# Two trunk layers on one core: a fourth weight slot, adaLN bias outside TensorE, sums by token group, gate rows by DMA broadcast

**Profile.** One profiled execution on the slowest core, in us unless ns is written; L12 is line 12 of the kernel. 1 busy time (PEld: TensorE's weight loads), 2 busy tenths in 40 slices (PEclk: granted clock), 3 DMA queues, 4 the chain that ended last, 5 costly groups with the idle time before them and its releaser, 6 DMA issues.

```text
span 1621.1 us, 21397 instructions
## 1 busy us (share of the span) xinstructions
PE 1427.2 (88%) x8593; PEld 695.1 (43%) x8593; DVE 582.8 (36%) x1280; ACT 321.2 (20%) x602; POOL 72.9 (4%) x118
## 2 busy tenths in 40 slices
PE   4898998799988989999599987888899888998892
PEld 1334556434434444444244445464344444443431
DVE  1224434323423233333447135352333333333333
ACT  1101323111212112112210234121121112121111
POOL 2300000000000000000111033000000000000000
PEclk9999998999989999999889998899999999999997
DMA  9976965699999999999856400086999999998991
GB/s 342 327 283 226 344 227 213 261 406 420 390 394 386 404 410 421 390 403 420 322 177 194 137 33 13 1 337 258 422 420 373 401 409 384 422 421 359 421 399 72
DMA packets 104643, 512.26 MB, mean 316 GB/s; under 512 B 8773, under 2 KB 9968, under 8 KB 54496
## 3 DMA queue, kind: packets, MB, share of 16 engines
q1 hardware_dynamic: 99664, 497.55, 76.8%
q0 software_dynamic: 4880, 13.33, 2.5%
HBM read 505.50 MB, written 2.23 MB: 313 GB/s over the span
## 4 chain that ended last, share of the span: by engine, by line
PE 76%; DMA 15%; DVE 4%; issue 2%; SPq 2%; ACT 1%; DVEq 0%; POOL 0%; ACTq 0%
PE bank L981 25%; DMA big<-in_w_up_dram 13%; PE bank L617 11%; PE bank L1004 8%; PE bank L966 6%; PE bank L1013 6%; PE bank L607 4%; PE bank L627 3%; PE bank L819 2%; PE bank L924 2%; DMA big<-in_w_ada_dram 2%; SPq L446 2%; PE bank L630 1%; PE bank L931 1%; PE bank L758 1%
## 5 line engine op out<-in xcount | busy, mean ns | idle before, releaser
L981 PE MATMUL bank<-big 128*64 128x512 f32 (+2 forms) x2048 | 416.9, 646 | 80.9 <-DMA big<-in_w_up_dram 79.2
L981 PEld LDWEIGHTS bank<-big 128*64 128x64 f32 (+2 forms) x2048 | 136.3, 138 | 355.1 <-issue 355.1
L1004 PE MATMUL bank<-big 128*64 128x512 f32 (+2 forms) x1024 | 197.1, 597 | 1.0 <-DVE big L1673 1.0
L617 PE MATMUL bank<-big,hT 128*128 128x512 f32 (+1 forms) x416 | 175.1, 581 | 6.2 <-issue 5.6
L966 PEld LDWEIGHTS bank<-onehot,big 128*128 128x128 bf16 x2592 | 145.8, 98 | 42.6 <-issue 42.6
L966 PE MATMUL bank<-onehot,big 128*128 128x128 bf16 x2592 | 162.4, 219 | 0.0
L1013 PE MATMUL bank<-big,back 128*128 128x512 bf16 x648 | 148.7, 379 | 6.1 <-DVE big L1692 6.1
L1665 DVE TENSOR_TENSOR big<-big,bank 128x256 f32<-128x256 f32 x54 | 22.7, 421 | 356.8 <-ACT big L1245 356.8
L1251 ACT ACTIVATE big<-bank,sl 128x512 bf16<-128x512 f32 x108 | 74.2, 687 | 347.0 <-PE bank L1004 347.0
L1686 DVE SCALAR_TENSOR_TENSOR xn<-bank,sl,big 128x512 f32<-128x512 f32 x108 | 81.1, 751 | 141.8 <-ACT big L1251 141.8
L617 PEld LDWEIGHTS bank<-big,hT 128*128 128x128 f32 x416 | 79.4, 192 | 99.7 <-issue 97.4
(11 more groups left out here) (290 smaller groups left out, 1083.3 us busy)
## 6 DMA issues: line engine op xcount, KB each, us to landing
big<-in_w_gate_dram SPq DMA_DIRECT2D x128, 1024.0 KB, 10.8
big<-in_w_up_dram SPq DMA_DIRECT2D x128, 1024.0 KB, 12.9
big<-in_w_down_dram SPq DMA_DIRECT2D x128, 1024.0 KB, 13.5
big<-in_w_ada_dram SPq DMA_DIRECT2D x24, 2048.0 KB, 11.6
big<-in_w_in_rec_dram SPq DMA_DIRECT2D x8, 2048.0 KB, 11.0
big<-in_w_in_attn_dram SPq DMA_DIRECT2D x4, 2048.0 KB, 8.1
big<-in_w_out_attn_dram SPq DMA_DIRECT2D x2, 2048.0 KB, 10.5
big<-in_w_out_rec_dram SPq DMA_DIRECT2D x2, 2048.0 KB, 10.1
```

Source lines behind the costliest of these rows:

```text
L617: mm = pe.matmul(bk[:, 0:w.shape[2]], hT[:, c, g * P:(g + 1) * P], w[:, c, :], start=(c == 0), stop=(c == KC - 1))
L981: mm = pe.matmul(gub[r, :], hg[:, b, c, r], gu_slot[(n0 + q) % U][:, :, c, :], start=(c == 0), stop=(c == KC - 1))
L1004: mm = pe.matmul(yb[half][r, :], hsT[:, f, r], d_slot[(n0 + q) % U][:, f, half * 512:(half + 1) * 512], start=(f == 0), stop=(f == 1))
```

**Starting point.**

- median of 3 runs: 1623.13 us (1622.0 to 1625.53)
- profiled execution: 1622.87 us, span 1621.1 us
- TensorE matmul busy: 1427.2 us (88%)
- VectorE / ScalarE / GpSimd busy: 582.8 / 321.2 / 72.9 us
- mean granted TensorE clock: 0.944
- DMA: 512.26 MB, mean 316 GB/s
- chain that ended last, by engine: TensorE 76%, DMA 15%, VectorE 4%, issue 2%, SyncE's queue 2%

**Reference program.**

```python
def adaln(cvec, w, b):
    m = jax.nn.silu(cvec) @ w + b
    return jnp.split(m[:, None, :], N_MOD, axis=-1)
...
def modulate(h, shift, scale):
    return h * (1 + scale) + shift
...
# moe: sigmoid scores, top 8 of 64 experts for each token
        hb = jax.nn.silu(xb @ w_gate[e]) * (xb @ w_up[e])
...
# trunk, per sub-layer: x = x + gate * sublayer(modulate(rmsnorm(x, g), shift, scale))
```

**Patch.** Until the first adaLN tile of layer 1, weights go through four slots; the fourth lies in work space whose former tenants (filter weights and taps) move up. The jobs of MID are put in another order. The bias matmul of each adaLN tile is gone: for shift and scale rows the bias is added with the eviction's follow-up on VectorE (`bmod`), for layer 0's gate rows at their eviction (`brow`), for layer 1's kept rows at theirs (`bkeep`, on VectorE and no more on ScalarE). Rope moves from behind MID to behind adaLN tile 11. The first adaLN tile of layer 1 comes ahead of attention's first unit. The level masks of the recurrence are loaded as bytes and no longer copied. Layer 1's kept rows are written to DRAM by GpSimd's queue and read back as broadcasts into `gates`. Behind each expert loop the overflow test comes first, and the sums of one token group release that group's norm. The slot mask `back` is computed ahead of the loop's subtractions. The final norm's weights are loaded earlier, and the outputs are stored by SyncE's queue.

```diff
...
     return (place, np.concatenate(list(out.values()), axis=1).astype(np.float32),
-            np.concatenate(masks, axis=1).astype(np.float32))
+            np.concatenate(masks, axis=1).astype(np.uint8))
...
     PRE = [("ada", 0), ("ada", 1), ("mod", 0), ("ada", 2), ("ada", 3), ("mod", 1)]
-    MID = [("filt", 0), ("in", 0), ("ada", 4), ("ada", 5)] + [("gate", i) for i in range(4)]
-    MID += [("filt", 1), ("in", 1), ("ada", 6), ("ada", 7), ("mod", 2)]
-    MID += [("filt", 2), ("in", 2), ("ada", 8), ("ada", 9), ("mod", 3), ("filtw", 0), ("filtw", 1)]
-    MID += [("in", 3), ("ada", 10), ("ada", 11)] + [("gate", i) for i in range(4, 8)]
-    MID += [("spec", 0), ("spec", 1), ("spec", 2), ("nab", 0), ("nab", 1), ("in", 4)]
+    MID = [("in", 0), ("filt", 0), ("ada", 4), ("ada", 5), ("in", 1)] + [("gate", i) for i in range(4)]
+    MID += [("filt", 1), ("ada", 6), ("ada", 7), ("in", 2), ("mod", 2), ("filt", 2), ("ada", 8), ("ada", 9)]
+    MID += [("in", 3), ("mod", 3), ("filtw", 0), ("filtw", 1), ("ada", 10), ("ada", 11), ("in", 4)]
+    MID += [("gate", i) for i in range(4, 8)] + [("nab", 0), ("nab", 1), ("spec", 0), ("spec", 1), ("spec", 2)]
...
     PAIRS = [("mod", 0), ("mod", 1), ("keep", 0), ("mod", 2), ("mod", 3), ("keep", 1)]
-    ATT = []
+    ATT = [("ada", 0)]
     for u in range(NU + 2):
...
         ATT += [("v", u - 2)] if 0 <= u - 2 else []
-        ATT += [PAIRS[u // 2 - 1]] if u % 2 == 0 and u >= 2 else []
-        ATT += [("ada", u)] if u < N_ADA else []
+        ATT += [PAIRS[u // 2]] if u % 2 == 1 and u < N_ADA else []
+        ATT += [("ada", u + 1)] if u + 1 < N_ADA else []
...
         gain = sb("gain", [P, 4, KC])
+        bmod = sb("bmod", [P, 2, 4, KC])
         wr = sb("wr", [P, KC, NE])
...
         spec = sb("spec", [P, 3, 512])
-        fact = wk[0:64, 1280:1792].rearrange("p (a n) -> p a n", a=4)
-        hfil = wk[:, 1792:2816].rearrange("p (a n) -> p a n", a=2)
-        hdif = wk[:, 2816:3328]
-        fw1 = wk[0:33, 3328:3392]
-        fw2, fw3 = wk[0:64, 3392:3456], wk[0:64, 3456:3520]
-        dsk = wk[0:1, 3520:4032]
-        fw4 = wk[0:64, 4032:5056]
+        fact = wk[0:64, 4096:4608].rearrange("p (a n) -> p a n", a=4)
+        hfil = wk[:, 4608:5632].rearrange("p (a n) -> p a n", a=2)
+        hdif = wk[:, 5632:6144]
+        fw1 = wk[0:33, 6144:6208]
+        fw2, fw3 = wk[0:64, 6208:6272], wk[0:64, 6272:6336]
+        fw4 = wk[0:64, 6336:7360]
+        dsk = proj[0:1, 1, 3328:3840]
...
+        n_pre = T["ada", 1, 0]
+        SLOT = [n % 4 for n in range(n_pre)] + [(n - n_pre + 1) % 3 for n in range(n_pre, len(order))]
+        USE = [SLOT[:n].count(SLOT[n]) for n in range(len(order))]
+        BEFORE = [max([m for m in range(n) if SLOT[m] == SLOT[n]], default=None) for n in range(len(order))]
         def slot(n):
-            return wring[:, n % 3, :].rearrange("p (c n) -> p c n", c=KC)[:, :, 0:order[n].shape[2]]
+            if SLOT[n] == 3:
+                return slot3[:, :, 0:order[n].shape[2]]
+            return wring[:, SLOT[n], :].rearrange("p (c n) -> p c n", c=KC)[:, :, 0:order[n].shape[2]]
...
-            eng.wait_ge(wt_in[n % 3], 16 * (n // 3 + 1))
+            eng.wait_ge(wt_in[SLOT[n]], 16 * (USE[n] + 1))
...
                 for n in range(a, b):
-                    if n >= 3 and n - 3 not in early:
-                        sp.wait_ge(mm_done, tile_job[n - 3] + 1)
-                    sp.dma_start(slot(n), order[n]).then_inc(wt_in[n % 3], 16)
+                    if BEFORE[n] is not None and BEFORE[n] not in early:
+                        sp.wait_ge(mm_done, tile_job[BEFORE[n]] + 1)
+                    sp.dma_start(slot(n), order[n]).then_inc(wt_in[SLOT[n]], 16)
                     if n == 0:
...
                         sp.dma_start(x[:, 1, :], A["x_sample"][0]).then_inc(x_in, 16)
-                    if n == 3:
+                    if n == 4:
                         sp.dma_start(cst[:, early_cst:], A["cst"][:, early_cst:]).then_inc(cst_in, 16)
...
                     load_tiles(T["in", 1, 0], T["in", 1, 3], early=range(T["in", 1, 0]))
-                    sp.wait_ge(x_ready, 1)
+                    sp.wait_ge(x_ready, 2)
+            for g, o in enumerate(("y_prompt", "y_sample")):
+                sp.wait_ge(xn_ready, 9 + g)
+                sp.dma_start(out[o][0], fin[:, g, :]).then_inc(y_out, 16)
...
             pool.memset(cT[:, :, :], 0.0).then_inc(c_ready, 1)
-            pool.memset(bias24, 0.0).then_inc(row_zero, 1)
-            pool.wait_ge(row_zero, 1)
-            pool.dma_start(bias24[0:2 * N_ADA, :], A["b_ada"].rearrange("l (i n) -> (l i) n", n=512)).then_inc(bada_in, 16)
+            pool.memset(bkeep, 0.0).then_inc(row_zero, 1)
             for i, (w, l) in enumerate([("norm_mix", 0), ("norm_mix", 1), ("norm_ffn", 0), ("norm_ffn", 1)]):
                 pool.dma_start(gain[:, i, :], A[w][l].rearrange("(p c) -> p c", c=KC)).then_inc(gain_in, 16)
+            for l in range(2):
+                for i, v in enumerate((0, 1, 3, 4)):
+                    pool.dma_start(bmod[:, l, i, :], A["b_ada"][l, v * D:(v + 1) * D].rearrange("(p c) -> p c", c=KC)).then_inc(gain_in, 16)
             pool.dma_start(fw1, A["filt_w1"][0]).then_inc(filt_in, 16)
...
             pool.wait_ge(mod_ready, 1)
-            pool.dma_start(lmf, A["lmask"]).then_inc(small_in, 16)
+            pool.dma_start(brow, row(A["b_ada"][0, 2 * D:3 * D], D)).then_inc(brow_in, 16)
+            pool.wait_ge(row_zero, 1)
+            for i, v in enumerate((2, 5)):
+                for half in range(2):
+                    r, c = 2 * ROWS * i + ROWS * half, v * D + half * 512
+                    pool.dma_start(bkeep[r:r + G, :], A["b_ada"][1, c:c + 512].unsqueeze(0).to_broadcast([G, 512])).then_inc(bkeep_in, 16)
+            pool.dma_start(lmask[:, :], A["lmask"]).then_inc(small_in, 16)
             pool.dma_start(sink[:, :], row(A["sink_a"][0], 8)).then_inc(small_in, 16)
...
             pool.dma_start(cv_b, A["cache_b_v"][0, 0].rearrange("t h d -> t (h d)")).then_inc(att_in, 16)
+            drained(pool, J["gate", 3, 0])
+            pool.dma_start(brow, row(A["b_ada"][0, 5 * D:6 * D], D)).then_inc(brow_in, 16)
             drained(pool, J["in", 4, 0] + 1)
...
                 pool.dma_start(out[o][0, 0].rearrange("t h d -> t (h d)"), proj[:, 0, lo:lo + n]).then_inc(kv_out, 16)
-            pool.wait_ge(x_ready, 1)
+            drained(pool, J["keep", 1, 1])
+            for n in range(8):
+                r = ROWS * (n // 2) + n % 2
+                pool.dma_start(rows[n:n + 1, :], gsave[r:r + 1, :]).then_inc(rows_out, 16)
+            pool.wait_ge(x_ready, 2)
             pool.dma_start(wr[:, :, :], A["w_router"][1].rearrange("(p c) e -> p c e", c=KC)).then_inc(wr_in, 16)
...
                     n += 1
+            pool.wait_ge(rows_out, 16 * 8)
+            for n in range(8):
+                i, half, g = n // 4, n // 2 % 2, n % 2
+                pool.dma_start(gates[:, g, i, half * 512:half * 512 + 512], row(rows[n], 512)).then_inc(gate_in, 16)
             pool.wait_ge(q_ready, 2)
...
             keys(1)
-            pool.wait_ge(x_ready, 2)
+            pool.wait_ge(xa_ready, 6)
             pool.dma_start(fng, row(A["final_norm"], D)).then_inc(fn_in, 16)
-            for g, o in enumerate(("y_prompt", "y_sample")):
-                pool.wait_ge(xn_ready, 9 + g)
-                pool.dma_start(out[o][0], fin[:, g, :]).then_inc(y_out, 16)
             pool.wait_ge(kv_out, 64)
...
                     q = c % NT
-                    pe.matmul(bk[ROWS * q:ROWS * (q + 1), :], cT[:, c, :], w[:, c, :], start=(c < NT), stop=(c >= KC - NT and q > 0))
-                pe.wait_ge(bada_in, 16)
-                pe.wait_ge(cst0_in, 16)
-                pe.matmul(bk[0:ROWS, :], cs("dup", 2 * (N_ADA * l + i), ROWS), bias24, start=False, stop=True).then_inc(mm_done, 1)
+                    mm = pe.matmul(bk[ROWS * q:ROWS * (q + 1), :], cT[:, c, :], w[:, c, :], start=(c < NT), stop=(c >= KC - NT))
+                mm.then_inc(mm_done, 1)
...
                 v = (0, 1, 3, 4)[i]
+                pe.wait_ge(cst0_in, 16)
                 drained(pe, J["ada", 2 * v + 1, l])
...
                 mm.then_inc(mm_done, 1)
-            def kept_gates():
-                pe.wait_ge(selg_ready, 1)
-                for i in range(8):
-                    pe.matmul(fill(pe, J["gate", i, 1])[:, :], selg[:, i, :], gsave[:, :], start=True, stop=True).then_inc(mm_done, 1)
...
                                                ysp[:, a, half * 512:(half + 1) * 512], start=False, stop=(last and a == 2))
-                    mm.then_inc(c_done, 1)
+                            if last:
+                                mm.then_inc(c_done, 1)
...
                     transposes("hTmix1", xn, lambda g: pe.wait_ge(xn_ready, 4 + g + 1))
-                    kept_gates()
                     project_in1()
...
                 if n >= 8:
-                    act.wait_ge(x_ready, 2)
```

(97 more changed lines are left out.)

**Effect.** Run time went down by 1.3%.

The kernel after takes 1603.57 us (median of 4 runs, 1601.84 to 1607.13), against 1623.7 us before on the same chip. The ratio is 0.9872 with a 95% interval of 0.9857 to 0.9888: 20 us faster, where 43 us were forecast. The time lies 7.6 us above the top of the forecast range.

The account below looks back on a forecast made before the run. TensorE was taken to bound the kernel before the expert loops, weight transfers the first 33 us; the loops got no change. Terms 5 + 9 + 7 + 3 + 13 + 6 = 43 us gave 1580 us, range 1569 to 1596.

Parts of the forecast that it names:

- Layer 0, the step that failed: Ahead of the first expert loop: fourth slot 5 us, bias matmuls 9 and 7 us, rope 3 us; 24 us in all.
- 10 us lost: Allowance in the range: 10 us are lost where weight transfers take up the pace that TensorE gives back.
- The fourth slot: Start of layer 0: fourth adaLN tile asked for at once, constants later, so it was expected 5 us earlier.
- The bias matmuls: End of each adaLN tile, 0.85 us on the chain: removing eleven in layer 0 gives 9 us, twelve in layer 1 7.
- Rope: Layer 0: rope moved ahead of the last projection takes away a wait, 3 us.
- Between the layers: First expert loop to layer 1's first projection: earlier norm and no gate matmuls on the chain, 13 us in all.
- the eight matmuls and the select: Between the layers, 813.41 to 824.23 us: gate matmuls and the first gate's select leave the chain, 10.8 us.
- the square root's table: Norm between the layers: with this table already loaded, the second group's norm can start another 1 us earlier.
- End: After the second expert loop: final-norm load of 4.00 us leaves the chain; sums by group and stores bring 6 us.
- a gain by stores from SyncE's queue: End of the kernel: with sums by group, these stores bring the gain from the 4.00 us load to 6 us.
- The way to a slower kernel: GpSimd's 16 more small DMAs and four bias loads delay others; expert transfers slip 30 us, ending at 1630 us; slower: 0.02.

**Why the prediction was right in direction and wrong in size.**

**The main cause.** The gain comes from behind the expert loops, not from layer 0. The kernel before with only the parts behind the loops (gate rows by DMA broadcast, sums by group, overflow test ahead, early square root, slot mask ahead, earlier final-norm weights, stores from SyncE's queue) took 1599.82 us on one chip and 1604.25 us on another, ratios 0.9837 and 0.9866; the full change gave 0.9872 and 0.9864. Its largest piece is that eight matmuls, which spread layer 1's gate rows and stood alone on the chain between the layers, are gone: with the DMA broadcasts alone the kernel took 1619.9 us, 7.6 us less than before. The layer-0 parts alone gave 0.9976 (0.9961 to 0.9991), 3.9 us. In the traces the stretch from the last down projection of the first loop to layer 1's first projection fell from 36.4 to 19.8 us, and from the second loop's to the end from 34.3 to 28.8 us. 3.3 us went back in layer 1 ahead of the second loop. That is 18.7 of the 19.0 us between the profiled spans.

**Layer 0, the step that failed: 24 us forecast, 5.1 us seen ahead of the first expert loop (3.4 us in a second trace of the same kernel), 3.9 us measured with these parts alone, and no gain measured beside the rest.** The forecast took TensorE's matmuls and waits as the bound. For the transfers it took 3 us off in layer 1's tiles and let the range allow for 10 us lost; 19 us were. In the two profiles the 5.1 us add up so: the second input projection began 1.0 us earlier and took 1.9 us longer, from its end to the first matmul of attention's list it took 69.0 us instead of 73.4 us, attention (157.72 to 231.54 us before, 154.25 to 225.73 us after) took 71.5 us instead of 73.8 us, and the rest up to the loop 0.7 us longer. Term by term:

- *The fourth slot, 5 us at the start.* The forecast read the 15.31 us of the fourth adaLN tile as a late request and as sharing with the constants. The tile is now asked for about 4 us earlier (its issue ends at 14.40 us instead of 18.27 us) and the constants come after it, yet its matmuls start at 33.64 us against 33.08 us. The timeline of the full change, 30 to 70 us (start, length, engine, operation, idle time before it and its releaser):

```profile
33.64 1.92 PE L652 MATMUL bank<-big,cT 128*32 128x512 f32 x16 [1.78 <-DMA big<-in_w_ada_dram]
...
42.68 15.56 PE L642 MATMUL bank<-big,hT 128*128 128x512 f32 x32 [3.28 <-DVE hT L1380]
```

  The DMA engines were already full: 387 GB/s at a share of 1.04 from 20 to 30 us before, 388 GB/s at 1.04 after. Asking earlier changed the order of the bytes and not their rate. The Trainium skill, "DMA: Bandwidth & Descriptors", section "Issuing engines are not separate DMA queues", has DMAs that the scalar, sync or gpsimd engine starts run on the same 16 DMA engines; this trace agrees: from 40 to 50 us, while GpSimd issues loads of its own all the time, the DMA share is 1.01 at 371 GB/s, no more than with SyncE's loads alone. The first projection came 2.9 us earlier (42.68 against 45.54 us; 45.27 us in the second trace of the full change), and the second came at 69.41 us against 70.38 us (70.50 us in the second trace). Until then the DMA engines had moved some 24 MB (an estimate, 343 GB/s for 69.41 us). In between TensorE was busy for 4.69 of 10 us, at a granted clock of 0.65, a mean of the two levels of 2.4 GHz (1.00) and 1.2 GHz (0.50):

```profile
60.00:70.00 10.00, 4.69 (x25) 1.18 (x18) 2.29 (x6) 0.49 (x2) 0.00 (x0) 0.65 1.04 384
```

  so the second projection began at the lower level (granted clock 0.74 from 69 to 77 us, 1.00 before) and took 15.84 us where it took 13.93 us before. The slot does act, but later: with three slots instead of four, layer 0's output projection started at 233.85 us against 225.73 and 227.92 us in two traces with four, and the first expert loop began at 300.03 us, later than the 298.80 us of the kernel before.

- *The bias matmuls.* Eleven of layer 0's twelve were priced at 9 us. Only six of them (0.85 us each on the chain before) lie behind the point at 70 us up to which transfers set the pace, so 5 us were to be had. In layer 1's twelve tiles 7 us were forecast. With one matmul of the same size put back in each of them (10 us of work), the stretch from layer 0's last input projection to its output projection grew by 4.9 us (94.1 to 99.0 us) and the time by 2 us, within its interval. With half of the bytes of these tiles it shrank by 4.9 us (to 89.3 us). So with these matmuls TensorE set the pace there, and without them the transfers did, after half of the 10 us. A row that shows TensorE 62.00 of 62.00 us busy says what the first bound is, not how far below it the second one lies; the DMA share of 0.95 in the same row hinted at that. The new order of jobs cost something too: with the matmul put back attention took 76.3 us (153.03 to 229.35 us) against 73.8 us in the kernel before, which has as many. No run separates the parts of these 2.5 us.

- *Rope, 3 us.* This was a misreading. The wait of 3.6 us ahead of attention was for the evictions of the turned queries and keys on VectorE (nine, 6.93 us), and not for rope, which was done at 148 us. The wait is 3.9 us after, and the first adaLN tile of layer 1, put ahead of attention, did not fill it: it stood behind the same evictions (its first matmul is at 154.25 us).

- *In the profile of the full change, what reached the first loop was lost in it.* The first loop began 5.1 us earlier, and its last down projection started at the same time (787.81 us). In four traces of kernels with the layer-0 parts and four slots it took 494.2, 492.0, 494.2 and 491.8 us; in four without them 489.0, 491.7, 488.5 and 490.8 us. TensorE's waits for expert weights in it are 42.6, 42.9, 40.7 and 42.1 us against 38.4, 41.2, 38.6 and 39.7 us. The means differ by 3 us, and those of the waits by 2.6 us: by these means about 3 us of the 5 went into waits for the same bytes. With the layer-0 parts and three slots the loop took 491.5 us. The loop's matmuls and bytes are the same. Why the transfers take longer there was not found; chance in nine traces is not excluded, and the spread of single runs (1619.54 to 1629.74 us of the kernel before on one chip) is larger than the effect.

**Between the layers: 13 us forecast, 16.6 us measured, less 3.3 us given back later.** The gate rows by DMA broadcast alone shortened the stretch by 9.4 us (36.4 to 27.0 us) and the kernel by 7.6 us (1619.9 us). The forecast was right that the eight matmuls and the select would leave the chain and that the projection would pay for the clock: its four first tiles took 56.59 us instead of 54.93 us (58.24 us in the second trace). The eight matmuls took 10.16 us before partly because they began at the lower level of the clock: the granted clock was 0.70 over them, and where it was 0.83, in the kernel with only the layer-0 parts, they took 8.52 us. Windows before and after, 807 to 830 us (TensorE's wait for the norm ends at 807.98 us before and at 802.12 us after):

```profile
807.00:830.00 23.00, 19.60 (x46) 10.17 (x47) 13.90 (x24) 6.51 (x14) 3.02 (x5) 0.71 0.50 180
```

```profile
807.00:830.00 23.00, 22.39 (x49) 9.98 (x50) 7.56 (x9) 4.68 (x7) 4.21 (x8) 0.92 0.72 250
```

The Trainium skill, "TensorE: Matmul & The Clock Gate", Part 1, has the engine at 1.2 GHz by default until activity releases it to 2.4 GHz. The traces agree: behind the wait of 10.7 us the transposes and the gate matmuls began slow before (granted clock 0.50 from 800 to 814 us, 0.70 over the gate matmuls), and with these taken out part of the slow time passed to the projection (0.88 from 807.6 to 820 us). Sums by group, the slot mask, the early square root and the overflow test ahead were worth 7.2 us more (27.0 to 19.8 us), where 3.5 us had been forecast. The first sum started 2.0 us earlier (795.30 instead of 797.31 us), and the rest came behind the last sum: the norm's square of the first group now runs on ScalarE under the second group's sums, so that the last sum ends at 800.69 us and the normalised tile is there at 802.08 us; before it was 803.09 and 807.93 us. One step of the forecast did not happen: the square root's table, loaded ahead of time, was to save 1 us. The trace shows a load of 1.28 us for the early root (793.67 us), another ahead of the square (795.18 us) and a third ahead of the norm's own root (799.24 us). The load left the chain all the same, as a gain of the sums by group: it now runs under the second group's sums, and the early root was of no use. Why the table had to be loaded again the runs do not show; between the early root and the square stands only the branch of the overflow test, which holds a sigmoid and was not taken, and the second group's square (800.90 us) ran behind a root without a load.

**End: 6 us forecast, 5.4 us measured.** With the final norm's weights loaded early the 4.00 us of the load left the chain. The last norm ended at 1589.77 us, 16.5 us behind the start of the last down projection instead of 23.7 us; 1.7 us of these 7.2 us were lost between that norm and the end of the span (12.3 us instead of 10.6 us), which is the stores and what follows them. That part of the forecast, a gain by stores from SyncE's queue, was not seen: over nine traces it is 11.2 to 12.3 us with SyncE's queue and 10.6 to 11.9 us with GpSimd's.

**The way to a slower kernel**, GpSimd's queue holding up layer 1, did not come about. 3.3 us went back between layer 1's first projection and the second expert loop (270.7 to 274.0 us; 273.2 to 274.2 us in every kernel with the broadcasts), but not in waits. Windows of that stretch, before and after:

```profile
824.23:1094.97 270.74, 243.63 (x795) 132.72 (x794) 119.20 (x220) 62.14 (x103) 40.41 (x56) 0.94 0.35 121
```

```profile
807.61:1081.63 274.02, 247.84 (x794) 136.83 (x795) 118.25 (x219) 62.98 (x104) 45.13 (x65) 0.93 0.40 141
```

TensorE's idle time is 27.1 us before and 26.2 us after, and none of it is put down to a transfer. The same matmuls were busy for 4.2 us longer, 1.7 us of it in the first four tiles. The kernel with only the layer-0 parts, which has no broadcasts, took 272.3 us there, with 246.2 us of matmuls. By the granted clock (0.94 before, 0.93 after and in that kernel) the lower level fell on more of them.

**What to carry to other kernels.**

Before pricing matmuls that are taken away, read the DMA share and GB/s of that very stretch, and count how many bytes stand ahead of the tile in question: 24 us of TensorE's time became 5 us at the first loop, where the share was 1.04 from 60 to 70 us and 0.95 to 1.01 in attention. Work at a serial point between two stages, where every other engine waits, paid nearly in full: 16.6 us came from the one between the layers, against 13 us forecast. Check in the trace that work moved ahead of a serial point is still done when it is needed: the early table load was undone before its use. A deeper ring added no rate while transfers were full (342 and 343 GB/s up to 70 us); it helped where TensorE had idled behind it (4.4 us of the 60 us from 90 us on).

**What the runs showed of the hardware.**

- From 20 to 30 us, where SyncE's queue is full of 2 MB tiles, every trace has 384 to 389 GB/s at a DMA share of 1.03 or 1.04. The share alone does not give the rate: in the first expert loop of the kernel after it is 419 GB/s at 1.01 (360 to 400 us).
- Idle time was paid for twice at the second input projection: behind 5.3 us of idle time from 60 to 70 us its 32 matmuls took 15.84 us at a granted clock of 0.74 (69 to 77 us). With half of the adaLN bytes, behind 2.3 us of idle time, they took 13.97 us at 1.00.
- Broadcasting 8 rows of 512 floats to 128 partitions by DMA, behind layer 1's first projections, took the place of 10.16 us of TensorE on the chain, and no wait of TensorE in that stretch is put down to a transfer.
- A load of ScalarE's function table takes 1.28 us, and a table loaded early can be loaded again before its use: three loads stand between 793.67 and 800.52 us.
- The first expert loop, with the same matmuls and bytes, took 488.5 to 494.2 us in nine traces.
